# Own keys, own values and second keys computed channel tile by channel tile in a hybrid attention layer

## The diff under test

The own values and the own keys of a channel tile are multiplied as soon as the tile is modulated, and so are the second keys (pair 1). The value products of pair 0 have 512 columns in one bank; the forget columns (`fb`) of the first two blocks move to the window products, which are 264 columns wide there. Two value units of pair 1 run ahead of the last tile. `c`, spread over partitions, is read from PSUM by the modulation of scale and shift; gain and shift are finished on ScalarE. x is multiplied by its rstd first. The rounding of pairs 0 and 1 then takes gain and shift in one ScalarE pass, done twice (hi, and full). Each key product is three of 256 columns in every pair, two channel tiles share a bank, and ScalarE and VectorE read it with no sum between. The lo halves of the first eight weight units go to GpSimd, each in two parts, and the lo of the keys to VectorE. x tiles 0 and 1 and the value units are loaded beside the modulation's weights.

```diff
-K_RING = 4
+K_RING = 3
+ADA_SLOTS = 5
-    def key_products(n, ct, k):
-        o, h, cols = ps[:, k_bank(n * K_TILES + ct), :], h_of(n), slice(ct * P, (ct + 1) * P)
-        nc.tensor.matmul(o, wk_hi[:, k, cols], h[:, k, :], start=(k == 0), stop=False)
-        return nc.tensor.matmul(o[:, 0:PT_], wk_lo[:, k, cols], h[:, k, 0:PT_], start=False, stop=(k == KT - 1))
+    def key_products(o, h, ct, k, begin, end):
+        cols = slice(ct * P, (ct + 1) * P)
+        nc.tensor.matmul(o, wk_hi[:, k, cols], h[:, k, 0:PT_], start=begin, stop=False)
+        nc.tensor.matmul(o, wk_hi[:, k, cols], h[:, k, PT_:2 * PT_], start=False, stop=False)
+        return nc.tensor.matmul(o, wk_lo[:, k, cols], h[:, k, 0:PT_], start=False, stop=end)
# TensorE, first two pairs
-        if n == 0:
-            own_keys()
-            values(0, 0, 0)
-            values(0, 0, 1)
-            values(0, 1, 0)
-            token_sums(1)
-            values(0, 1, 1)
-            spread(1)
+    for k in range(KT):
+        if k == KT - 1:
+            pe.wait_ge(ada_used, 2 * KT)
+            for half in range(2):
+                value_products(1, 0, half, range(KT - 1))
+        first_values(k)
+        first_keys(0, k)
+        if k == 0:
+            token_sums(1)
+            spread(1)
+        elif k == 1:
+            first_keys(1, 0)
+        if k:
+            first_keys(1, k)
+    for half in range(2):
+        value_products(1, 0, half, (KT - 1,))
+    values(1, 1, 0)
+    values(1, 1, 1)
+    token_sums(2)
+    window(0, 0)
+    spread(2)
+    window(0, 1)
+    window(1, 0)
+    window(1, 1)
# VectorE
-    nc.vector.scalar_tensor_tensor(w, w, 1.0, c_row[:, 0:w.shape[-1]], ALU.mult, ALU.mult, accum_out=ada[:, t:t + 1])
+    c = ps[:, C_BANK:C_BANK + 2, :].rearrange("p h c -> p (h c)")
+    nc.vector.scalar_tensor_tensor(w, w, 1.0, c, ALU.mult, ALU.mult, accum_out=ada[:, t:t + 1])
+    def scale_by_rstd(n):
+        for half in range(2):
...
+            nc.vector.tensor_tensor(xt[:, n, part, :], xt[:, n, part, :], rstd, ALU.mult).then_inc(xr_ready, 1)
+    def first_h_lo_of(n, k):
+        nc.vector.tensor_tensor(h[:, k, PT_:2 * PT_], xt[:, n, k, :], f32(h[:, k, 0:PT_]), ALU.subtract)
-    def sum_k(idx):
-        nc.vector.tensor_reduce(k_sum[:, idx % 2, :], src, AX.X, ALU.add).then_inc(k_summed, 1)
+    def k_lo_of(n, pair):
+        nc.vector.tensor_tensor(lo, ps[:, k_bank(n, pair), :], f32(hi), ALU.subtract).then_inc(k_lo_ready, 1)
# ScalarE
+    def modulate(k):
+        act.wait_ge(ada_used, 2 * k + 1)
+        nc.scalar.activation(gain[:, k:k + 1], ada[:, k:k + 1], ACT.Identity, scale=mod_cols[:, 0, k:k + 1], bias=gain_bias[:, k:k + 1])
+        act.wait_ge(ada_used, 2 * k + 2)
+        nc.scalar.activation(shift[:, k:k + 1], ada[:, KT + k:KT + k + 1], ACT.Identity, bias=mod_cols[:, 2, k:k + 1])
+    def first_h_of(n, k):
+        nc.scalar.activation(h_of(n)[:, k, 0:PT_], x, ACT.Identity, scale=gain[:, k:k + 1], bias=shift[:, k:k + 1])
+        nc.scalar.activation(x, x, ACT.Identity, scale=gain[:, k:k + 1], bias=shift[:, k:k + 1])
# loads
+    load_x(0)
     load_ada(0)
-    load_x(0)
-    for a in range(1, KT):
-        if a % 2:
-            load_unit(WK[a // 2])
-        load_ada(a)
-    for u in WV:
-        load_unit(u)
-    load_x(1)
+    load_unit(WV[0])
+    load_unit(WK[0])
+    load_x(1)
+    load_ada(1)
+    for j in range(1, len(WV)):
+        load_ada(2 * j)
+        load_unit(WV[j])
+        load_unit(WK[j])
+        load_ada(2 * j + 1)
```

More of the change, by code:

```diff
@@ L286, in build @@
     no_m = {(x[1], x[2] // 5): n for n, x in enumerate(maxima)}
-    split_units = [u for u in range(UNITS) if u not in WG]
+    first_units = [u for pair in zip(WV, WK) for u in pair]
+    first_no = {u: n for n, u in enumerate(first_units)}
+    split_units = first_units + [u for u in range(WA[0], UNITS) if u not in WG]
     split_no = {u: n for n, u in enumerate(split_units)}
-    LATE_WV = WV[2:]
-    raw_units = [u for u in range(UNITS) if u not in LATE_WV and u not in OWN_RAW]
+    raw_units = [u for u in range(WA[0], UNITS) if u not in OWN_RAW]
     raw_no = {u: n for n, u in enumerate(raw_units)}
-    vector_lo = [u for u in split_units if u in WK or u in WV or u >= U_TILE]
-    pool_lo = [u for u in split_units if u not in WK and u not in WV]
+    vector_lo = [u for u in split_units if u >= U_TILE]
+    pool_lo = [u for u in split_units if u not in first_no]
     vector_lo_no, pool_lo_no = ({u: n for n, u in enumerate(part)} for part in (vector_lo, pool_lo))
@@ L336, in build @@
         h_own = sb("h_own", [P, KT, 2 * PT_], F32R)
[L337 to L341, removed]
+        kva = sb("kva", [P, 4, AW])
+        raw = sb("raw", [P, RAW, 4 * AW])
+        with ExitStack() as start:
+            raw_first = sb("raw_first", [P, RAW, 2 * VF], F32, start)
+        wd_hi = sb("wd_hi", [P, WD, 4 * AW], F32R)
+        wd_lo = sb("wd_lo", [P, WD, 4 * AW], F32R)
+        c_row = sb("c_row", [P, D])
         with ExitStack() as early:
@@ L346, in build @@
             ones = sb("ones", [P, P], F32, early)
+            with ExitStack() as start:
+                ada_c = sb("ada_c", [P, 1, 2, D], F32, start)
             earlier = sb("earlier", [P, P], F32, early)
@@ L424, in build @@
         c_placed = sem("c_row_placed")
-        g_loaded = sem("gain_loaded")
+        mod_loaded = sem("modulation_columns_loaded")
+        bias_ready = sem("gain_bias_ready")
+        mod_ready = sem("gain_and_shift_ready")
         small = sem("small_loaded")
         bf_loaded = sem("forget_bias_loaded")
-        ada_loaded = [sem(f"ada_loaded{i}") for i in range(4)]
+        ada_loaded = [[sem(f"ada_{what}_loaded{i}") for what in ("scale", "shift")] for i in range(ADA_SLOTS)]
         ada_used = sem("ada_used")
@@ L432, in build @@
         out_unit_loaded = [sem(f"out_unit_loaded{i}") for i in range(len(OWN_RAW))]
-        late_loaded = [sem(f"late_value_unit_loaded{i}") for i in range(2)]
+        first_loaded = [sem(f"first_unit_loaded{i}") for i in range(len(first_units))]
+        first_lo = sem("first_unit_lo_halves")
         unit_hi = sem("unit_hi")
@@ L626, in first_stage_over @@
             for i in range(K_RING):
-                eng.wait_ge(k_stored[i], K_STORES * FIRST_K // K_RING)
+                eng.wait_ge(k_stored[i], K_STORES * len(range(i, FIRST_K, K_RING)))
             for i in range(2):
@@ L662, in store_k @@
+                    for part in range(2):
+                        sp.dma_start(ada_of(a)[:, part], I["ada_t"][a, part]).then_inc(ada_loaded[a % ADA_SLOTS][part], 16)
+                def store_k(n, pair):
+                    kp = n * K_PAIRS + pair
                     s0, s1 = PAIRS[n]
-                    sp.wait_ge(k_lo_ready, idx + 1)
-                    pair = slice(s0, s1 + 1, s1 - s0)
+                    sp.wait_ge(k_lo_ready, kp + 1)
+                    slots = slice(s0, s1 + 1, s1 - s0)
@@ L665, in store_k @@
                     for part, src in enumerate((k_hi, k_lo)):
                         for e in range(2):
-                            dst = kd[2 * ct + e, part].rearrange("r (s t) -> r s t", t=P)[:, pair, :]
-                            sp.dma_start(dst, f32(src[e * HD:(e + 1) * HD, idx % K_RING, :]).rearrange("r (s t) -> r s t", t=P)).then_inc(k_stored[idx % K_RING], 16)
+                            for c in range(2):
+                                dst = kd[2 * (2 * pair + c) + e, part].rearrange("r (s t) -> r s t", t=P)[:, slots, :]
+                                sp.dma_start(dst, f32(src[e * HD:(e + 1) * HD, kp % K_RING, c]).rearrange("r (s t) -> r s t", t=P)).then_inc(k_stored[kp % K_RING], 16)
@@ L697, in _ @@
                 sp.dma_start(key_mask[:], I["key_mask"].rearrange("s (n p) -> (s n) p", p=P)).then_inc(mask_loaded, 16)
-                for u in WA:
-                    load_unit(u)
-                load_x(2)
-                store_k(0, 0)
-                store_k(0, 1)
-                nxt = WG[0]
[L704 to L708, removed]
+                load_x(3)
+                for b in range(2):
+                    store_v(0, b)
+                for n in range(2):
+                    for pair in range(K_PAIRS):
+                        store_k(n, pair)
+                nxt = WG[0]
+                for n in range(1, NP):
+                    if n > 1:
+                        if n + 2 < NP:
+                            load_x(n + 2)
+                        for pair in range(K_PAIRS):
+                            store_k(n, pair)
                     for b in range(2):
@@ L813, in _ @@
                 assert made[0] == EARLY_CONSTS, made[0]
[L815 to L829, removed]
+                for u in first_units:
+                    hi, lo = unit_parts(u)
+                    gp.wait_ge(unit_hi, split_no[u] + 1)
+                    width = hi.shape[-1] // 2
+                    for half in range(2):
+                        cols = slice(half * width, (half + 1) * width)
```

(189 more changed lines are left out.)

347 lines of the change are left out of this document (148 added, 199 removed).

## The computation

```python
ada = c @ w_ada + b_ada;  shift, scale, gate = split(ada, 3)
h = rms_norm(x, g_norm) * (1 + scale) + shift          # x: 2048 tokens x 1024
qa, ka, va, za, qb, kb, vb, fb, zb, ga, gb = split_cols(h @ w_in, sizes)
# branch A: window attention (2 key heads) on qa, ka, va
# branch B: forgetting attention, 8 heads: kb, vb of 512 columns each, fb of 8
# gates, output projections, residual, final norm
```

## Where the time went without the edit

| what | value |
|---|---|
| median of 3 runs | 504.19 us |
| profiled execution, own time | 506.11 us |
| its span (slowest core, core 6) | 504.4 us |
| TensorE busy / VectorE / ScalarE / GpSimd | 453.5 / 349.1 / 243.3 / 169.9 us |
| first key product of pair 0 starts | 25.57 us |
| first value product of pair 0 | 56.32 us |
| first key product of pair 1 / pair 2 | 76.1 us / 106.67 us |
| DMA rate, 10 to 20 and 20 to 30 us | 311 and 328 GB/s |
| squares of x tile 0 on ScalarE start | 11.91 us |
| TensorE busy, 108 to 250 us | 139.81 of 142.00 us |
| TensorE busy, 300 to 400 us | 96.86 of 100.00 us |

### Profiler output for the unedited kernel

How to read it: one execution, slowest core, us unless ns; L and a number is a source line. 1 busy time by engine, 2 the same in 40 slices (tenths; PEclk the granted TensorE clock), 3 DMA queues, 4 the chain that set the end, 5 groups by cost and what they waited for, 6 DMA issues and landing times. The chain is left out here.

```text
span 504.4 us, 7617 instructions; the slowest of 8 cores (497.8 to 504.4 us)
## 1 busy us (share of the span) xinstructions
PE 453.5 (90%) x2654; PEld 386.4 (77%) x2654; DVE 349.1 (69%) x690; ACT 243.3 (48%) x461; POOL 169.9 (34%) x200
## 2 busy tenths in 40 slices
PE   2665989999999999999979999999998999999993
PEld 0543987999898989899957877788866777777782
DVE  1587687647877777684578544656669999847756
ACT  2411644513232425142373466676578876775432
POOL 3000051101111111104044674678734635246550
PEclk9995899999999999999998999999999999999997
DMA  7977827473465655533353454378775657816802
GB/s 229 321 239 258 306 52 212 107 242 95 126 233 142 210 167 170 152 99 92 108 183 125 147 172 150 116 262 288 245 263 179 242 181 252 324 43 211 331 0 83
DMA packets 47903, 92.72 MB, mean 184 GB/s; under 512 B 5157, under 2 KB 32229, under 8 KB 44518
## 3 DMA queue, kind: packets, MB, share of 16 engines
q1 hardware_dynamic: 47866, 92.24, 56.7%
HBM read 72.15 MB, written 20.07 MB: 183 GB/s over the span
## 5 line engine op out<-in xcount | busy, mean ns | idle before, releaser
L591 POOL TENSOR_TENSOR wd_lo<-raw,wd_hi 128x512 fp32r<-128x512 f32 (+1 forms) x40 | 64.8, 1620 | 68.0 <-ACT wd_hi L1246 67.3
L829 POOL TENSOR_TENSOR k_lo<-k_sum,k_hi 128x256 fp32r<-128x256 f32 x32 | 23.4, 741 | 187.4 <-ACT k_hi L1283 168.6
L938 PE MATMUL ps<-h_ring,wk_hi 128*128 128x512 f32 x224 | 79.4, 397 | 2.2 <-DVE k_sum L1522 2.2
L906 PE MATMUL ps<-wv_hi,h_ring 128*128 128x264 f32 (+1 forms) x224 | 63.8, 285 | 0.0
L907 PE MATMUL ps<-wv_lo,h_ring 128*128 128x264 f32 (+1 forms) x224 | 63.2, 282 | 0.0
L908 PE MATMUL ps<-wv_hi,h_ring 128*128 128x264 f32 (+1 forms) x224 | 63.2, 282 | 0.0
L939 PE MATMUL ps<-h_ring,wk_lo 128*128 128x256 f32 x224 | 62.6, 280 | 0.0
L906 PE MATMUL ps<-wd_hi,h_own 128*128 128x512 f32 (+1 forms) x144 | 58.0, 403 | 4.6 <-DVE wd_lo L591 3.1
L591 DVE TENSOR_TENSOR wd_lo<-raw,wd_hi 128x512 fp32r<-128x512 f32 x38 | 31.4, 828 | 42.5 <-ACT wd_hi L1246 42.3
L1246 ACT ACTIVATE wd_hi<-raw 128x1024 fp32r<-128x1024 f32 x40 | 42.0, 1056 | 33.2 <-PE ps L908 30.5
L908 PE MATMUL ps<-wd_hi,h_own 128*128 128x512 f32 (+1 forms) x144 | 55.9, 388 | 0.0
(11 more groups left out here) (256 smaller groups left out, 1093.0 us busy)
## 6 DMA issues: line engine op xcount, KB each, us to landing
raw<-in_w_units SPq DMA_DIRECT2D x56, 512.0 KB, 4.8
ada_w<-in_ada_t SPq DMA_DIRECT2D x8, 1025.0 KB, 17.1
xt<-in_x_t SPq DMA_DIRECT2D x8, 1024.0 KB, 8.1
v_parts<-v_st SPq DMA_DIRECT2D x16, 512.0 KB, 3.6
kA<-k_parts SPq DMA_DIRECT2D x8, 1024.0 KB
v<-v_parts SPq DMA_DIRECT2D x8, 1024.0 KB, 6.1
k_parts<-k_hi SPq DMA_DIRECT2D x64, 64.0 KB, 2.3
k_parts<-k_lo SPq DMA_DIRECT2D x64, 64.0 KB, 2.3
```

Source lines behind the costliest of these rows:

```text
L591: engine.tensor_tensor(lo[:, cols], raw_of(u)[:, cols], f32(hi[:, cols]), ALU.subtract).then_inc(done, 1)
L829: gp.tensor_tensor(k_lo[:, idx % K_RING, :], k_sum[:, idx % 2, :], f32(k_hi[:, idx % K_RING, :]), ALU.subtract).then_inc(k_lo_ready, 1)
L906: nc.tensor.matmul(o, hi, w_hi, start=begin, stop=False)
L938: nc.tensor.matmul(o, wk_hi[:, k, cols], h[:, k, :], start=(k == 0), stop=False)
```

## Forecast, written ahead of the run

TensorE was taken to bound the kernel except at its start; 21 + 56 + about 8 us put the third pair at 85 instead of 106.7 us, a 21 us gain less a microsecond for later waits: 484 us, range 478 to 494.

## Timing with the edit

Run time went up by 1.9%.

The changed kernel takes 514.49 us (median of 4 runs, 511.58 to 515.93) against 504.44 us before. The ratio is 1.0187, with a 95% interval from 1.0157 to 1.0218: it is slower by about 1.9%, where 484 us was forecast; whether by more than 2% is open.

The account below looks back on a forecast made before the run.

Parts of the forecast that it names:

- What bounds the kernel: Whole kernel: TensorE bounds it nearly everywhere except at its start, already busy 48.92 of 51.70 us between 56.3 and 108 us.
- Three key products of 256 columns cost what 512 + 256 did: Key products: next one starts after 0.23 us for 512 columns, 0.12 for 256, so TensorE's work does not shrink.
- Products of own values, own keys and second keys fill the start: Before the third pair: 56 us of full-clock products took 81 us, so 25 us idle or slow clock could be filled.
- Start near 21 us, since x is loaded first: Kernel start: with the x tile first, TensorE's products begin near 21 us instead of 25.6.
- About 8 for products at the low clock before the stream is dense and for waits on the second x tile: Start to third pair: allowance of about 8 us on top of 56 us of products, for low clock and x tile waits.
- the forecast 85 us: Third pair's first product: expected at 85 us instead of 106.7, the sum 21 + 56 + about 8.
- Supply is not the bound: Start: loads end near 48 us, the last tile is there near 52 us, with about 22 us of products behind it.
- The way to a slower kernel: Modulation: per-tile waits keep the clock low, third pair at 113 us, 510 us total; slower by over 2% given 0.04.

## Afterwards

### Why the prediction was wrong

**The main cause** of the loss is a pair of waits behind the modulation, made by the order of the instructions and not by their work. After the last value products of the second token pair TensorE waited 5.7 us for the sum of squares of the third x tile, which VectorE had behind the lo half of a key pair that itself waited for a store; then 5.8 us for a copy of a window bank, which ScalarE had behind the rounding of the third x tile. Behind each of them the granted clock was low (0.83 on average over 80 to 120 us), which cost the window products another 4.1 us. With the two places in the queues exchanged, and nothing else, the kernel took 500.1 us instead of 514.5: a ratio to the kernel before, run beside each, of 0.987 (0.985 to 0.989) instead of 1.019. That is shown. The two waits and this slow clock are 15.6 of the 29 us by which the keys of the third token pair came later than forecast; the other 13 lie in the later start and the head, below. Each of the two waits counts: with only the window copies moved forward, the stretch from the last value product to the keys of the third pair fell from about 28 to 20 us on the six cores that kept their clock, and with the sum of squares moved too to 14 to 16. That run's own time (518.96 us, with two or more cores at a low clock in every execution) does not show it. The root of the first wait is the late store that the ring of three slots waits for; a fourth slot was not tried.

Point by point:

- **What bounds the kernel** (TensorE, except in its first 56 us): right. The third pair's first key product moved from 106.7 to 114.1 us and the span from 504.4 to 512.4, and with the order mended to 99.8 and 497.8: from that product to the end are 397.7, 398.3 and 398.0 us, so its shift reaches the end whole.
- **Three key products of 256 columns cost what 512 + 256 did**: nearly right. Put in the kernel before alone they cost 1.4 us (ratio 1.0027, interval 1.0005 to 1.0049).
- **Products of own values, own keys and second keys fill the start**: right where it ran. From 40 to 85 us TensorE was busy 44.7 of 45.0 us.
- **Start near 21 us, since x is loaded first**: missed, it was 25.05 on the slowest core and 21.8 to 24.6 on the others. The squares began 4 us earlier (7.84 against 11.91 us), but on the slowest core VectorE took 3 us longer for three operations on two columns (below), and it scales the whole x tile (2.35 us) and makes the next modulation row (1.22 us) ahead of the first lo half.
- **"About 8 for products at the low clock before the stream is dense and for waits on the second x tile"**: this step failed. From 25.05 to 114.1 us are 89 us for 56 us of products, so 33 where the sum had 8. The second x tile's sums and scale held all products from 29.6 to 40.3 us (10.7), the two waits of the tail took 11.5, and the low clock about 8.5 (1.8 for the first tile, 2.6 at 40 to 46 us, 4.1 in the windows); some 2 us are not put down to anything. These 25 us over the forecast 8 and the later start (4 us) are the whole way from the forecast 85 us to 114.1. I had counted the products and each engine's load, and had not followed one queue: VectorE had 8 us of idle time, and the tile that TensorE wanted was behind it. The 32 one-column products (4.6 us) in place of a reduce and 4 such products were not in the sum either: with the reduce put back, and the two orders mended, the second own tile came 11.5 us after the first instead of 15.2, and four undisturbed cores reached the third pair 1.5 to 3.3 us sooner after their start. The kernel's own time was not shown to gain by that (512.3 us, with four or more cores at a low clock in every execution).
- **Supply is not the bound**: right in that no wait of TensorE from 25 to 114 us ended with a load, and none from 41 to 85 us with a tile. But the last own tile was ready at 66 us, not near 52, and the margin was thin: with the second keys put off to channel tile 4 (514.5 us, no gain shown) TensorE ran short of tiles, busy 5.6 of 9 us at 40 to 49 us, while VectorE was busy 7.6 and ScalarE 8.1.
- **The way to a slower kernel** was named (a third pair at 113 us, 510 us), with 0.04 for slower by over 2%. It met the time of the third pair to a microsecond, which is luck, for its mechanism was another: not the clock through the whole modulation, which was back at its full level from 46 us until the tail's waits, but queues. I gave too little chance to a start whose order was all new.

### What to carry to other kernels

When work is interleaved over engines, write down for each engine the instruction that stands just ahead of the one the bottleneck waits for, and what that one waits for; sums of busy time show whether the work fits, not whether it arrives. A short instruction that frees the bottleneck (a copy of a bank, a sum for a statistic) goes ahead of a long group that waits for something else; here two such exchanges turned 1.9% slower into 1.3% faster. And a hole can cost more than its length: behind the two waits (11.5 us) the products ran at the low clock, which cost another 4.1 us.

### What the runs showed of the hardware

- Three of VectorE's operations on 128x2 elements in SBUF took 1.07, 1.19 and 1.20 us on the slowest core of the changed kernel, instead of 0.16, while GpSimd ran its four lo halves of 128x520 and 128x512 back to back (15.20 to 20.16 us, about 1.25 each):

```profile
15.20 2.52 POOL L878 TENSOR_TENSOR wv_lo<-raw,wv_hi 128x520 fp32r<-128x520 f32 x2 [9.38 <-ACT wv_hi L1337]
17.68 2.48 POOL L878 TENSOR_TENSOR wk_lo<-raw,wk_hi 128x512 fp32r<-128x512 f32 x2
```

```profile
16.67 1.07 DVE L1599 TENSOR_TENSOR rstd_cols<-rstd_cols 128x2 f32<-128x2 f32 x1 [0.27 <-ACT rstd_cols L1351]
17.77 1.19 DVE L1600 TENSOR_TENSOR rstd_cols<-rstd_cols 128x2 f32<-128x2 f32 x1
18.99 1.20 DVE L1601 TENSOR_SCALAR rstd_cols<-rstd_cols 128x2 f32<-128x2 f32 x1
20.22 0.16 DVE L1617 TENSOR_TENSOR rstd_cols<-rstd_cols 128x2 f32<-128x2 f32 x1
```

  They end at 17.7, 19.0 and 20.2 us, each with one of GpSimd's. The trace agrees for the two TENSOR_TENSOR rows; in which mode the TENSOR_SCALAR ran it does not show. The other cores vary by how GpSimd's work falls: on core 0, where its second pair of halves starts 0.34 us after the first ends, two operations are held (0.67 and 1.17 us), on cores 6 and 7 one (0.50 and 0.56), and TensorE waits 4.44 us for the scale on core 2, 2.99 on core 0 and 1.82 on core 6. In the kernel before GpSimd has no work there, and that wait is 1.48 us. No run moved GpSimd's work away, so this is read from the traces and not shown by an experiment.
- A matmul of 256 columns in place of half of one of 512 cost about 5 ns over 256 of them (1.4 us in all, 0.3 to 2.5 by the interval).
- In all nine executions of two kernels two, four or six cores, in neighbouring twos, had a mean granted clock of 0.91 to 0.93, and the other cores 0.97 or more: the changed kernel with only its window copies moved (518.96 us), and the one with both orders mended and VectorE's sums (512.33 us). In the profiled execution of the second, core 1 had 0.80 between 60 and 200 us and ended at 510.8 us, core 2 had 0.99 and ended at 491.4.
